# Attention with 64x64 tiles for scores and values, and softmax denominators summed on VectorE, in a fused decoder layer

## What was changed

- The probabilities of both heads of a step lie in one tile; there are four of them instead of six single ones.
- Scores: four matmuls of 64 rows by 64 columns instead of two of 64 by 128, and the causal mask in 64x64 pieces too.
- Values: four matmuls of 64 by 64 instead of two of 128 by 128. The two halves of the keys go to two PSUM banks, in each of which the two heads lie below one another; VectorE adds the banks. The ones column is gone.
- Denominators: VectorE adds the probabilities (`den_step`), mostly pairs of steps in bf16 and then into an f32 sum; two matmuls per pair of heads sum over the keys (`den_sum`), and VectorE scales and squares that (`den_scale`). ScalarE may write a probability tile again when the first sum that reads it is done.
- Order: the scores of the next step (two ahead in blocks 0 and 5 to 7) and the values stand side by side, and all FFN2 matmuls of a step come after them. The diagonal key blocks come in another order. The norms are split into parts and come later. 40 FFN2 matmuls are kept back in block 7 instead of 70.

```diff
...
-REST = 70
-N_CONST = 19
+REST = 40
...
-        pt = [at(f"pt{k}", o_pt + 1024 * k, [128, TB], BF16) for k in range(6)]
+        o_pts = [o_pt, o_pt + 2048, o_pt + 4096, o_act + 20480]
+        pt = [at(f"pt{k}", o_pts[k], [128, 2, TB], BF16) for k in range(4)]
+        den = at("den", o_arena + 78848, [128, 2, TB], F32)
...
+        def key_blocks(i):
+            own = [4 * i, 4 * i + 1, 4 * i + 2, 4 * i + 3]
+            return own if i == 0 else list(range(4 * i)) + own[1:] + own[:1]
+
         def pair_steps(i):
-            return [(pr, kb) for pr in range(4) for kb in range(nkb_of(i))]
+            return [(pr, kb) for pr in range(4) for kb in key_blocks(i)]
+
+        def ahead(i):
+            return 2 if i == 0 or i > EARLY else 1
+
+        def gn_at(i):
+            return (1, 4) if i > EARLY else (2, 2)
+
+        def ln_at(i):
+            return (4, 7) if i > EARLY else (3, 3)
...
+        def den_ops(i, j):
+            if i == 0:
+                return 2 if j == 3 else 1
+            if j >= 4 * i or j % 4 == 1:
+                return 1
+            return 0 if j % 2 == 0 else 2 if j == 3 else 3
...
+        def pt_read(i, s):
+            j = s % nkb_of(i)
+            if j < 4 * i:
+                s += 1 - j % 2
+                return den_at[(i, s)] - den_ops(i, s % nkb_of(i)) + 1
+            return den_at[(i, s)]
...
-                    b0 = 64 * half
-                    mm = e.matmul(both[half][:, n0:TB], KT[b0:b0 + 64, pr, kb * 128:(kb + 1) * 128],
-                                  qT[b0:b0 + 64, pr, n0:TB], start=True, stop=(dq < 0))
-                    if dq < 0:
-                        close_group(mm, ("s", i, s, half))
+                for part in range(2):
+                    for half in range(2):
+                        b0, k0 = 64 * half, 64 * part
+                        mm = e.matmul(both[half][k0:k0 + 64, n0:TB],
+                                      KT[b0:b0 + 64, pr, kb * 128 + k0:kb * 128 + k0 + 64],
+                                      qT[b0:b0 + 64, pr, n0:TB], start=True, stop=(dq < 0))
+                        if dq < 0 and part == 1:
+                            close_group(mm, ("s", i, s, half))
                 if dq >= 0:
-                    for half in range(2):
-                        mm = e.matmul(both[half][:, n0:n0 + 128], ident_b[:], mask_b[:], start=False, stop=True)
-                        close_group(mm, ("s", i, s, half))
+                    for part in range(2):
+                        for half in range(2):
+                            b0, k0 = 64 * half, 64 * part
+                            mm = e.matmul(both[half][k0:k0 + 64, n0:n0 + 128], ident_b[b0:b0 + 64, b0:b0 + 64],
+                                          mask_b[b0:b0 + 64, part, :], start=False, stop=True)
+                            if part == 1:
+                                close_group(mm, ("s", i, s, half))
...
                 def pv(s):
                     pr, kb = steps[s]
+                    j = s % nkb
                     n0 = max(0, kb - 4 * i) * 128
+                    if j == 0:
+                        for part in range(2):
+                            open_group(("po", i, pr, part), v_po, 12 * i + 3 * pr + part + 1, 4 + part)
+                    pe.wait_ge(a_v, 4 * i + 4)
+                    pe.wait_ge(v_v, 4 * i + 4)
+                    pe.wait_ge(a_p, 2 * (step0(i) + s) + 2)
                     for half in range(2):
-                        k = 2 * (step0(i) + s) + half
-                        if kb == 0:
-                            open_group(("po", i, pr, half), v_po, 8 * i + 2 * pr + half + 1, 4 + half)
-                        po = G.tile(("po", i, pr, half))
-                        pe.wait_ge(a_v, 4 * i + 4)
-                        pe.wait_ge(v_v, 4 * i + 4)
-                        pe.wait_ge(p_ones, 1)
-                        pe.wait_ge(a_p, k + 1)
-                        c0 = 2 * half
-                        mm = e.matmul(po[:, n0:TB], Vc[:, kb, pr, c0:c0 + 128], pt[(2 * s + half) % 6][:, n0:TB],
-                                      start=(kb == 0), stop=(kb == nkb - 1))
-                        if kb == nkb - 1:
-                            close_group(mm, ("po", i, pr, half))
-
-                def gn(pr):
-                    pe.wait_ge(a_gsq, 8 * i + 2 * pr + 2)
+                        for part in range(2):
+                            k0, c0, h0 = 64 * part, 66 * half, 64 * half
+                            mm = e.matmul(G.tile(("po", i, pr, part))[h0:h0 + 64, n0:TB],
+                                          Vc[k0:k0 + 64, kb, pr, c0:c0 + 64], pt[s % 4][k0:k0 + 64, half, n0:TB],
+                                          start=(j == 0), stop=(j == nkb - 1))
+                            if j == nkb - 1 and half == 1:
+                                close_group(mm, ("po", i, pr, part))
...
+                def den_sum(pr, key):
+                    bank = side_bank(0, key)
+                    pe.wait_ge(v_den, den_at[(i, (pr + 1) * nkb - 1)])
+                    ps = open_group(("D", i, pr), v_ds, 2 * (4 * i + pr) + 1, bank)
+                    e.matmul(ps[:], wa_b[:], dacc[:, 0, :], start=True, stop=False)
+                    mm = e.matmul(ps[:], wb_b[:], dacc[:, 1, :], start=False, stop=True)
+                    close_group(mm, ("D", i, pr))
+
+                def gn_heads(pr, key):
+                    bank = side_bank(1, key)
+                    pe.wait_ge(a_gsq, 4 * i + pr + 1)
+                    pe.wait_ge(v_ds, 2 * (4 * i + pr) + 2)
+                    ps = open_group(("ga", i, pr), a_gln, 4 * i + pr + 1, bank)
+                    e.matmul(ps[:], blk_b[:], osq[:], start=True, stop=False)
+                    mm = e.matmul(ps[:], we_b[:], dsc[:], start=False, stop=True)
+                    close_group(mm, ("ga", i, pr))
+
+                def gn_conv(pr, key):
...
-                    if 0 < s < len(steps) - 1 and i > EARLY:
-                        qk(i, s + 1)
-                    fill(total * (2 * s + 1) // (2 * len(steps)), (i, s, 0))
-                    if 0 < s < len(steps) - 1 and i <= EARLY:
-                        qk(i, s + 1)
+                    if 1 < s + ahead(i) < len(steps):
+                        qk(i, s + ahead(i))
                     pv(s)
-                    fill(total * (2 * s + 2) // (2 * len(steps)), (i, s, 1))
-                    if s >= nkb and s % nkb == 2:
-                        gn(s // nkb - 1)
+                    fill(total * (s + 1) // len(steps), (i, s))
+                    if s >= nkb and s % nkb == 0:
+                        den_sum(s // nkb - 1, (i, s))
+                    if s >= nkb and s % nkb == gn_at(i)[0]:
+                        gn_conv(s // nkb - 1, (i, s))
+                    if s >= nkb and s % nkb == gn_at(i)[1]:
+                        gn_heads(s // nkb - 1, (i, s))
                 last = len(steps)
                 if i > 0:
-                    fill(total + TAIL // 2, (i, last))
-                gn(3)
+                    fill(total + TAIL // 4, (i, last, 0))
+                den_sum(3, None)
+                gn_conv(3, None)
                 if i > 0:
-                    fill(total + TAIL, (i, last))
+                    fill(total + TAIL // 2, (i, last, 1))
+                gn_heads(3, None)
...
+                    act.wait_ge(v_den, pt_read(i, s - 4) if s >= 4 else pt_read(i - 1, 4 * nkb_of(i - 1) + s - 4))
                 for half in range(2):
                     k = 2 * (step0(i) + s) + half
                     h = 2 * pr + half
                     ps = group(("s", i, s, half))
-                    e.activation(pt[(2 * s + half) % 6][:, n0:TB], ps[:, n0:TB], AF.Exp, bias=biasT[:, kb, h:h + 1],
+                    e.activation(pt[s % 4][:, half, n0:TB], ps[:, n0:TB], AF.Exp, bias=biasT[:, kb, h:h + 1],
...
             def po_copy(i, pr):
                 if pr > 0:
-                    dve.wait_ge(a_gsq, 8 * i + 2 * pr)
-                    dve.wait_ge(v_yT, 12 * i + 3 * pr)
-                dve.wait_ge(a_f, i + 1)
-                for half, np_ in ((0, 65), (1, 128)):
-                    h = 2 * pr + half
-                    ps = group(("po", i, pr, half))
-                    e.tensor_tensor(osb[half][0:np_, :].rearrange("p (a t) -> p a t", a=4),
-                                    ps[0:np_, :].rearrange("p (a t) -> p a t", a=4),
-                                    fsc[0:np_, :, h][:, :, None].broadcast_to([np_, 4, 128]),
-                                    ALU.mult).then_inc(v_po, 1)
+                    dve.wait_ge(a_gsq, 4 * i + pr)
+                    dve.wait_ge(v_yT, 8 * i + 2 * pr)
+                ps0 = group(("po", i, pr, 0))
+                ps1 = group(("po", i, pr, 1))
+                n = 12 * i + 3 * pr
+                dve.wait_ge(a_f, 2 * i + 2)
+                for part, ps, dst in ((0, ps0, osb), (1, ps1, otmp)):
```

(183 more changed lines are left out.)

42 lines of the change are left out of this document (22 added, 20 removed).

## The computation

```python
s = jnp.einsum('bhqd,bhkd->bhqk', qb, kb).astype(jnp.float32) * scale
s = s + F[:, :, q0:q1, None] - F[:, :, None, :q1]
s = jnp.where(kpos[None, :] <= qpos[:, None], s, -jnp.inf)
p = jax.nn.softmax(s, axis=-1)
outs.append(jnp.einsum('bhqk,bhkd->bhqd', p.astype(v.dtype), vb))
...
y = jnp.concatenate([att, cv], axis=-1).reshape(B, S, N_GROUPS, HEAD_DIM)
y = rmsnorm(y, group_norm_g.reshape(N_GROUPS, HEAD_DIM))
return y.reshape(B, S, MIX_WIDTH) @ w_out
```

## Baseline

| what | value |
|---|---|
| three timed runs | 3042.94, 3186.76, 3442.41 us (median 3186.76) |
| the profiled execution | 3050.82 us, span 3049.2 us on the slowest core |
| granted TensorE clock, 8 cores | 0.983 to 0.990 of 2.4 GHz |
| TensorE (PE) busy | 2867.0 us, 94% of the span |
| ScalarE (ACT) busy | 1487.5 us, 49% |
| VectorE (DVE) busy | 1127.3 us, 37% |
| GpSimd (POOL) busy | 179.9 us, 6% |
| chain that ended last | PE 84%, ACT 5%, issue 4%, DMA 4%, DVE 2% |

### Profiler output for the unedited kernel

The page is one execution under the profiler, slowest core; times in us unless marked ns, Lnnn a source line. Parts: engine busy times, 40 slices in busy tenths (PEclk is TensorE's granted clock), DMA queues, the critical chain, the costliest instruction groups (busy, mean ns, idle before and its releaser), DMA issues.

```text
span 3049.2 us, 42677 instructions; the slowest of 8 cores (3029.4 to 3049.2 us)
## 1 busy us (share of the span) xinstructions
PE 2867.0 (94%) x13571; PEld 1246.6 (41%) x13840; DVE 1127.3 (37%) x1832; ACT 1487.5 (49%) x2483; POOL 179.9 (6%) x322
## 2 busy tenths in 40 slices
PE   4999999999999979999999999999999999999997
PEld 2444444444444434444343343343334333433343
DVE  4323544333432444353353343243225222511343
ACT  4112243232333454445546646655774776587631
POOL 1010211111101000000000000000000000000000
PEclk8999999999999989999999999999999999999998
DMA  9474678867855524363363263345226222522253
GB/s 254 98 149 136 179 156 180 192 162 169 178 137 134 167 96 127 117 198 120 99 197 106 89 189 112 89 131 153 83 71 193 94 80 82 176 64 61 84 179 117
DMA packets 109317, 411.44 MB, mean 135 GB/s; under 512 B 14192, under 2 KB 14192, under 8 KB 102384
## 3 DMA queue, kind: packets, MB, share of 16 engines
q1 hardware_dynamic: 85968, 294.37, 31.9%
q0 software_dynamic: 23136, 114.33, 17.1%
HBM read 404.99 MB, written 72.37 MB: 157 GB/s over the span
## 4 chain that ended last, share of the span: by engine, by line
PE 84%; ACT 5%; issue 4%; DMA 4%; DVE 2%; SPq 0%; POOL 0%; DVEq 0%; ACTq 0%; POOLq 0%
PE pb L511 19%; PE pb L360 17%; PE pb L523 10%; PE pb L380 9%; PE pb L557 8%; PE pb L433 5%; PE pb L494 5%; PE pb L604 4%; DMA wsl<-sin 3%; PE pb L466 2%; PE pb L454 2%; PE pb L348 2%; ACT pt L780 1%; PE pb L439 1%; DMA ada_early<-adae 1%
## 5 line engine op out<-in xcount | busy, mean ns | idle before, releaser
L780 ACT ACTIVATE pt<-pb,biasT 128x512 bf16<-128x512 f32 (+3 forms) x1152 | 684.4, 649 | 347.4 <-PE pb L433 229.4
L511 PE MATMUL pb<-hF,wsl 128*128 128x512 bf16 x2744 | 714.5, 381 | 11.3 <-DVE sg L1151 4.9
L511 PEld LDWEIGHTS pb<-hF,wsl 128*128 128x128 bf16 x2816 | 259.2, 98 | 327.4 <-issue 64.3
L724 ACT ACTIVATE sl<-pb 128x512 bf16<-128x512 f32 x176 | 104.5, 594 | 520.9 <-PE pb L360 517.9
L557 PE MATMUL pb<-pt,Vc 128*128 128x512 bf16 (+3 forms) x1124 | 326.8, 368 | 31.0 <-DVE osb L1177 14.2
L360 PE MATMUL pb<-hT,W1g 128*128 128x512 bf16 x1373 | 332.2, 380 | 12.8 <-ACT hT L700 11.0
L523 PE MATMUL pb<-actT,wsl 128*128 128x512 bf16 x1371 | 339.7, 380 | 2.3 <-issue 0.5
L360 PE MATMUL pb<-hT,W1u 128*128 128x512 bf16 x1385 | 332.2, 380 | 1.3
L1151 DVE SCALAR_TENSOR_TENSOR sg<-th,pb 128x512 bf16<-128x512 f32 x176 | 121.0, 687 | 549.1 <-ACT th L839 499.9
L380 PE MATMUL pb<-actT,wd 128*128 128x512 bf16 x1166 | 262.0, 381 | 4.2 <-DVE actT L993 2.9
L433 PE MATMUL pb<-qT,KT 64*128 64x512 bf16 (+3 forms) x1152 | 215.8, 371 | 31.8 <-ACT nt L766 22.4
(11 more groups left out here) (135 smaller groups left out, 2289.2 us busy)
## 6 DMA issues: line engine op xcount, KB each, us to landing
wsl<-sin SPq DMA_DIRECT2D x88, 512.0 KB, 4.8
wsl<-s2g SPq DMA_DIRECT2D x88, 512.0 KB, 3.9
wsl<-s2u SPq DMA_DIRECT2D x88, 512.0 KB, 3.7
ada_late<-ada POOLq DMA_DIRECT2D x96, 256.0 KB, 4.0
wsl<-s2d SPq DMA_DIRECT2D x64, 384.0 KB, 3.2
wsl<-s2d SPq DMA_DIRECT2D x64, 320.0 KB, 2.9
wd<-s1d SPq DMA_DIRECT2D x48, 384.0 KB, 16.5
wsl<-sout SPq DMA_DIRECT2D x32, 512.0 KB, 4.3
```

The costliest lines, as they stand in the source:

```text
L511: mm = e.matmul(ps[:], wv[:, kc, (fc % 2) * 128:(fc % 2 + 1) * 128], hF[:, kc, :], start=(kc == 0), stop=(kc == 7))
L780: e.activation(pt[(2 * s + half) % 6][:, n0:TB], ps[:, n0:TB], AF.Exp, bias=biasT[:, kb, h:h + 1], scale=0.125).then_inc(a_p, 1)
```

## Measured

The kernel needs nearly the same time, 0.49% more.

The changed kernel takes 3058.1 us (3055.6 to 3060.6) where the kernel before takes 3042.94 us (3039.65 to 3042.94). The ratio is 1.0049, with a 95% interval of 1.0031 to 1.0066: slightly slower, 15 us, where 2974 us was forecast. The profiled execution took 3058.19 us.

What follows compares the result with a forecast made beforehand. TensorE was taken to set the pace, with ScalarE near in block 7. Savings of 110 us less 14, 28 and 5 gave about 63 from 3043, so 2980, leaned to 2974 us; range 2905 to 3060.

Steps and rivals of the forecast that it cites:

- Four 64x64 quarters run at the same time: Blocks 1 to 6: quarters overlap like the score pair, values cost one pass, saving 0.21 us in 396 full-width steps' worth, 83 us.
- The strongest case against: Column halves don't overlap: values cost 0.43 us as now, scores about 0.22 more, 130 us more, about 3170 us.
- A stagger of four starts and twice the weight loads: Cost on TensorE of four staggered matmul starts and doubled weight loads: 0.05 us in each of 560 steps, 28 us.
- The other addition: Blocks 5 to 7 lose one change of tile shape between scores and values; lean from 2980 to 2974 us.
- The sum's terms for TensorE's own work: Savings of 110 us, less 14 for two more full matmuls per head pair and 28 for stagger and weight loads.
- New waits of about 5 us: Scores or FFN2 newly wait on VectorE, about 5 us; VectorE, from 37% busy, has room on average for 450 us more.
- Block 7 is limited by ScalarE: Block 7: ScalarE is near, so about 0.1 x 128 = 13 us saved, plus 6 us from 30 more hidden FFN2 matmuls.
- Block 0 stays: Block 0 has no filling, so its time was to stay unchanged.
- VectorE's rate: Weaker rival: VectorE adds at f32 rate, 1.4 us per two-head sum, more than a block 7 step; ends nearer 3040 us.

## Looking back

### Why the prediction was wrong

The forecast was 2974 us; the kernel took 3058.1 us, 15 us more than before. The main cause: the quarter tiles saved what they should, about 92 us of TensorE's work at full clock, and nothing of it reached the end. TensorE waits 76 us more (201.5 against 125.8 us, median of the cores), and it works 50 us longer at half clock (101.3 against 51.8), which costs another 25; with 8 us of small gaps and DMA waits these come to 109 us, and the median span grew by 17. The largest single source that an experiment isolates is the sums of the denominators on VectorE. With them cut down to 8 columns, and all order and waits kept, the kernel took 3020 us, 39 us less by the ratios (0.9922 against 1.0049) and 0.8% below the kernel before. That is somewhat less than half of the 84 us by which the forecast missed.

- **Four 64x64 quarters run at the same time, so that the values cost one pass instead of two: right.** The steady step of block 6 went from 1.72 to 1.52 us. The Trainium skill, page "TensorEngine Tiling (Array Packing)", section "Key Properties", says that different tiles can load weights and multiply in parallel; the trace agrees, four score quarters take 0.24 us. The strongest case against, that column halves don't overlap and 3170 us follow, did not occur.
- **A stagger of four starts and twice the weight loads, estimated at 28 us: not there.** No run shows such a cost: the measured saving per step is 0.20 us against 0.21 without it. The other addition, that blocks 5 to 7 lose a change of tile shape, was not there either: a step has one change into tiles and one back in both kernels. The sum's terms for TensorE's own work came to 110 - 14 - 28 = 68 us; it measured about 92, in part because the sum priced the 128 steps of block 7 at 0.1 us each.
- **New waits of about 5 us: wrong, and this is the step that failed.** They measured 76 us. The share of busy time was read as room: VectorE's 37% became 52%, and it does have room on average. But it works in order, and its sums stand before the copies that free the banks of the values and before the operations that free FFN2's banks. Waits on those copies rose from 14 to 28 us, and with the sums cut down they were 15 again. In all the sums account for 26 us of waits and, with the clock, for 39 us of time.
- **The other 50 us of added waits: only in part explained.** TensorE's waits for FFN2's gate product (`sg` in the kernel) rose from 5 to 27 us, and they stayed at 27 with the sums cut down, so they are not the sums' work. They fell to 15 us without the norms' logarithms and to 2.4 with the old order in blocks 5 to 7, where the matmuls for norms and denominators don't stand in FFN2's two banks; but then the waits for probabilities rose from 49 to 73 us and the time did not fall.
- **Block 7 is limited by ScalarE: a gain of 13 + 6 us there was forecast, and it became 6 us longer.** Inside a pair of heads ScalarE was as fast as before (33.8 us of exponentials in 40 us of the changed kernel, against 31.5 before). With VectorE's sums cut down, block 7 and the end took 426.1 us, 14 us less than the 440.3 before. So most of the forecast gain was there, and the waits that the sums bring took it.
- **Block 0 stays: wrong by 7 us** (100.9 to 108.0). It has no FFN2 matmuls to fill in with, and it was as long with VectorE's later sums cut down and with the logarithms left out. That its chain now goes through VectorE is a reading of the kernel and was not tested.
- **The clock was left out of the sum.** It was 0.98 to 0.99 before, and taken as given. In the changed kernel a wait of 2.81 us was followed by six FFN2 matmuls in 2.74 us instead of 1.47. With the sums cut down and the norms' table loads gone the kernel has its quarter tiles and a clock of 0.985, so the tiles themselves don't lower it.
- **VectorE's rate: the feared 1.4 us per two-head sum, which would have ended nearer 3040 us, was half right.** All in bf16 a sum took 0.71 us, with an f32 operand 1.22. The Trainium skill, page "VectorE: DVE Perf Modes", section "What auto-detection actually checks", has a faster mode if every tensor is 16-bit with step one; the two durations agree with it.

Two explanations that looked good in the trace explain little. The function tables that ScalarE changes for the norm of each pair are what one sees before the longest waits; without them the changed kernel is 59 us faster, but the kernel before is 48 us faster too, so they explain about 11 us of the difference. And the norm matmuls in FFN2's two banks: with the old order in blocks 5 to 7 the ratio was 1.0024 (0.9994 to 1.0054), which can't be told from the changed kernel's 1.0049 (1.0031 to 1.0066).

What stays open: with VectorE's sums cut down and the tables gone the changed kernel is 38 us faster than the kernel before without its tables, where TensorE is busy 88 us less. The 46 us of waits between them are mostly waits for probabilities (16 us), for FFN2's gate product (14), and for the two other results of VectorE that free FFN2's banks (6 each), and 9 us of the time lie in block 0. No run splits these, and none takes back the other parts of the change: the new order of steps in blocks 1 to 4 and of the diagonal key blocks, four double probability tiles instead of six single ones, and 40 FFN2 matmuls kept back instead of 70. That a shorter step leaves the same fixed work of ScalarE at each pair less to hide under is argued, not shown.

### What to carry to other kernels

Work taken from a busy engine is a gain only as far as the others can deliver sooner: before a cut, list for each boundary of the loop what TensorE hides there, and how long it lasts, and shorten the step by the saving. A low busy share of an engine is no proof of room: here VectorE was busy for 37% of the span, and sums that stood, in its order, before operations that free TensorE's banks cost 39 us. And waits of some microseconds on TensorE must be priced with the clock behind them: here 76 us of added waits came with 25 us more.

### What the runs showed of the hardware

- Four 64x64 matmuls of 512 columns on the four quarters of the array run together: 0.24 us for the scores from their start to that of the values, where two full-array matmuls start 0.215 us apart. The four write two PSUM banks.
- The clock falls after the wait and not in it: TensorE is idle from 1882.2 to 1885.0, at full clock until 1886.5 and at half until 1893.3. It doesn't fall after each such wait: after the next one of 2.8 us only one of eight cores lost its full clock. In blocks 1 to 5 of the kernel before, whose waits for other engines are at most 1.7 us long, the clock is 1.00 on five cores; on the other three it falls once or twice for about 3 us, each time after a wait of 2.4 to 2.9 us for a DMA.
- Over six of the eight kernels measured here the low-clock time goes with the sum of the waits: 54 us at 89 us of waits, 90 at 126, 93 at 135, 110 at 163, 125 at 175, 155 at 202. The other two don't fit: 120 at 183 with the old order in blocks 5 to 7, and 137 at 247 with four FFN2 banks, where they are many short ones (149 us in 220 waits).
